# Reordering the opening and the shared latent of a two-layer decoder step

**Profile.** One profiled execution on the slowest core, in us unless ns is written; L12 is line 12 of the kernel. 1 busy time (PEld: TensorE's weight loads), 2 busy tenths in 40 slices (PEclk: granted clock), 3 DMA queues, 4 the chain that ended last, 5 costly groups with the idle time before them and its releaser, 6 DMA issues.

```text
span 2607.7 us, 45688 instructions
## 1 busy us (share of the span) xinstructions
PE 2407.7 (92%) x19640; PEld 2270.4 (87%) x19640; DVE 1230.6 (47%) x2232; ACT 651.6 (25%) x808; POOL 56.2 (2%) x83
## 2 busy tenths in 40 slices
PE   4999999899998599999997999999787779999999
PEld 2999999898987599999996999999566459999999
DVE  2544344465657754434454443445455325543443
ACT  2222122322223132211232222113333223221213
POOL 2000000000000000000000000000000100000000
PEclk8999999899999699999998999999898989999999
DMA  7343352433333034434332443322212422222322
GB/s 256 130 161 130 129 162 86 157 115 118 127 124 114 30 113 164 147 104 153 124 97 85 166 158 104 98 67 72 67 42 89 162 81 81 83 83 93 97 73 73
DMA packets 317324, 294.42 MB, mean 113 GB/s; under 512 B 15613, under 2 KB 290132, under 8 KB 316160
## 3 DMA queue, kind: packets, MB, share of 16 engines
q1 hardware_dynamic: 310336, 258.28, 30.7%
q0 software_dynamic: 6848, 34.11, 3.5%
HBM read 284.83 MB, written 7.51 MB: 112 GB/s over the span
## 4 chain that ended last, share of the span: by engine, by line
PE 87%; DVE 7%; ACT 3%; issue 1%; DMA 1%; POOL 1%; SPq 0%; DVEq 0%; ACTq 0%; POOLq 0%
PE ps L686 24%; PE ps L688 24%; PE ps L687 23%; PE ps L717 3%; PE ps L961 2%; PE ps L1230 1%; ACT w_hi L1366 1%; PE ps L1251 1%; DVE w_lo L1754 1%; PE ps L1272 1%; DVE rstd L2067 1%; PE ps L1200 1%; PE ps L1181 1%; PE ps L997 1%; PE ps L1182 1%
## 5 line engine op out<-in xcount | busy, mean ns | idle before, releaser
L686 PE MATMUL ps<-hn_hi,w_hi 128*128 128x260 f32 (+1 forms) x2608 | 765.1, 293 | 17.7 <-DVE z L2146 5.6
L688 PE MATMUL ps<-hn_hi,w_lo 128*128 128x260 f32 (+1 forms) x2608 | 748.2, 287 | 0.0
L687 PE MATMUL ps<-hn_lo,w_hi 128*128 128x260 f32 (+1 forms) x2608 | 747.9, 287 | 0.0
L1754 DVE TENSOR_TENSOR w_lo<-raw,w_hi 128x2048 fp32r<-128x2048 f32 (+5 forms) x200 | 380.9, 1907 | 372.6 <-ACT w_hi L1366 363.9
L686 PEld LDWEIGHTS ps<-hn_hi,w_hi 128*128 128x128 f32 x2608 | 500.6, 192 | 36.9 <-issue 25.8
L687 PEld LDWEIGHTS ps<-hn_lo,w_hi 128*128 128x128 f32 x2608 | 502.4, 193 | 0.1
L688 PEld LDWEIGHTS ps<-hn_hi,w_lo 128*128 128x128 f32 x2608 | 500.3, 192 | 0.0
L1366 ACT ACTIVATE w_hi<-raw 128x2048 fp32r<-128x2048 f32 (+4 forms) x193 | 318.9, 1654 | 602.6 <-DMA raw<-in_w_ffn_gu 403.0
L686 PE MATMUL ps<-hnb_hi,w_hi 128*128 128x260 f32 (+1 forms) x1456 | 416.5, 286 | 1.0 <-ACT ckn L1612 0.6
L688 PE MATMUL ps<-hnb_hi,w_lo 128*128 128x260 f32 (+1 forms) x1456 | 415.8, 286 | 0.0
L687 PE MATMUL ps<-hnb_lo,w_hi 128*128 128x260 f32 (+1 forms) x1456 | 413.6, 284 | 0.0
(11 more groups left out here) (364 smaller groups left out, 2798.3 us busy)
## 6 DMA issues: line engine op xcount, KB each, us to landing
raw<-in_w_ffn_gu SPq DMA_DIRECT2D x176, 512.0 KB
raw<-in_w_ada SPq DMA_DIRECT2D x144, 512.0 KB
raw<-in_w_ffn_down SPq DMA_DIRECT2D x96, 384.0 KB
raw<-in_hg_w_in SPq DMA_DIRECT2D x32, 512.0 KB
raw<-in_w_ffn_down SPq DMA_DIRECT2D x32, 256.0 KB
raw<-in_kv_w_ada SPq DMA_DIRECT2D x16, 512.0 KB
ss<-in_state_hgrn POOLq DMA_DIRECT2D x8, 512.0 KB, 7.0
out<-ss POOLq DMA_DIRECT2D x8, 512.0 KB, 3.4
```

What stands on the lines that cost most here:

```text
L686: pe.matmul(out, wh, xh[:, half], start=start, stop=False)
L687: pe.matmul(out, wh, xl[:, half], start=False, stop=False)
L688: return pe.matmul(out, wl, xh[:, half], start=False, stop=stop)
L1754: ins = dve.tensor_tensor(w_lo[r][:, c], raw[r][:, c], w_hi[:, r, c], ALU.subtract)
```

**Timings so far.**

| | before |
|---|---|
| time, median of 3 runs | 2610.51 us (2606.09 to 2611.65) |
| time of the profiled execution | 2609.33 us |
| its span | 2607.7 us |
| mean granted TensorE clock | 0.960 |
| PE busy | 2407.7 us (92%) |
| DVE busy | 1230.6 us (47%) |
| ACT busy | 651.6 us (25%) |
| chain that ended last: PE, DVE, ACT, issue, DMA | 87%, 7%, 3%, 1%, 1% |

**Task.**

```python
sc = silu(c)
mods = (sc @ w_ada[l] + b_ada[l]).reshape(Bn, 3, 3, D)[:, :, :, None, :]
def mod(y, j):
    return rmsnorm(y, g_norm[l, j]) * (1 + mods[:, j, 1]) + mods[:, j, 0]
x = x + 0.5 * mods[:, 0, 2] * swiglu(mod(x, 0), w_ffn_gu[l, 0], w_ffn_down[l, 0])
...
# shared_kv, ahead of the second layer
h = rmsnorm(x, kv_g_norm) * (1 + scale[:, None]) + shift[:, None]
z = h @ kv_w_down
return rmsnorm(z[..., :KV_RANK], kv_g_latent), rope(z[..., KV_RANK:], pos)
```

**Modification.** The slabs of the first scale are loaded and multiplied ahead of those of the first shift. The conditioning vectors and constants signal a semaphore of their own (`s_c`), and TensorE starts its modulation products on that one. SyncE, not GpSimd, loads x, behind the first four slabs. VectorE makes the page indices after the first feed-forward, not before it. Squares of x and scaled x are made between the two groups of modulation products, all squares before all scaled chunks. Between the layers, TensorE goes from the latent's products into the next feed-forward; norm, rotation and rows follow piece by piece, one behind each of its first four pairs of chunk and modulation slab, through the function passed as `beside`. The rows get four buffers and other PSUM banks. The diff is cut; left out are the arguments `beside` that some functions gain, the tiles that squares, roots and rows use, and two semaphore counts.

```diff
@@ -514,9 +516,13 @@
-            for j in range(ADA_FIRST):
+            for j in (1, 0):
                 for s in range(ADA_S):
                     ada(ada_v[0], j * D, s)
+                if j:
+                    for t in range(4):
+                        sp.dma_start(xr[:, t, :], a["x_prompt"][0, t * P:(t + 1) * P, :]).then_inc(s_xin, 16)
+                    sp.dma_start(xs[:], a["x_sample"].rearrange("b s d -> (b s) d")).then_inc(s_xin, 16)
             ffn(0, 0, ada_v[0], ADA_FIRST * D)
@@ -573,9 +579,9 @@
             pool.sem_inc(st_free, 1)
-            pool.dma_start(cst[:], a["consts"][:, 0:K_COMB]).then_inc(s_in, 16)
-            pool.dma_start(cr[0:1, :], a["c_prompt"]).then_inc(s_in, 16)
-            pool.dma_start(cr[1:SEQS, :], a["c_sample"]).then_inc(s_in, 16)
+            pool.dma_start(cst[:], a["consts"][:, 0:K_COMB]).then_inc(s_c, 16)
+            pool.dma_start(cr[0:1, :], a["c_prompt"]).then_inc(s_c, 16)
+            pool.dma_start(cr[1:SEQS, :], a["c_sample"]).then_inc(s_c, 16)
             rows_of = lambda v: v.rearrange("(c p) -> c p", p=P)
@@ -587,9 +593,6 @@
             pool.dma_start(vrow[V_LB:NVEC, :], a["hg_lb"].rearrange("l (c p) -> (l c) p", p=P)).then_inc(s_in, 16)
-            for t in range(4):
-                pool.dma_start(xr[:, t, :], a["x_prompt"][0, t * P:(t + 1) * P, :]).then_inc(s_xin, 16)
-            pool.dma_start(xs[:], a["x_sample"].rearrange("b s d -> (b s) d")).then_inc(s_xin, 16)
             pool.dma_start(lmask[:], a["level_masks"]).then_inc(s_tab, 16)
@@ -856,6 +859,8 @@
                             ada(m)
+                            if beside is not None and half == 0:
+                                beside(m)
                         due = True
@@ -1022,9 +1027,14 @@
-            pe.wait_ge(s_in, 16 * 13)
+            pe.wait_ge(s_c, 16 * 3)
             for c in range(KD):
-                pe.transpose(ps[:, 4, c * SEQS:(c + 1) * SEQS], cr[:, c * P:(c + 1) * P], ident[0:SEQS, 0:SEQS])
+                mm = pe.transpose(ps[:, 4, c * SEQS:(c + 1) * SEQS], cr[:, c * P:(c + 1) * P], ident[0:SEQS, 0:SEQS])
+            mm.then_inc(start_t, 1)
+            pe.wait_ge(start_c, 1)
+            for s in range(ADA_S):
+                ada(s)
+            pe.wait_ge(s_in, 16 * 10)
             pe.transpose(ps[:, 5, 0:NVEC], vrow[:], ident[0:NVEC, 0:NVEC])
@@ -1037,13 +1047,13 @@
             for c in range(KD):
-                mm = pe.transpose(ps[:, 7, c * NS:(c + 1) * NS], xs[:, c * P:(c + 1) * P], ident[0:NS, 0:NS])
+                mm = pe.transpose(ps[:, 4, 128 + c * NS:128 + (c + 1) * NS], xs[:, c * P:(c + 1) * P], ident[0:NS, 0:NS])
             mm.then_inc(x_t, 1)
+            ada_comb()
+            for s in range(ADA_S):
+                ada(s)
+            ada_comb()
             pe.wait_ge(x_placed, KD + 1)
-            for _ in range(ADA_FIRST):
-                for s in range(ADA_S):
-                    ada(s)
-                ada_comb()
             ffn(0, 0, hn_hi, hn_lo, hidden_a)
@@ -1069,26 +1079,38 @@
             T.add("slot")
-            pe.wait_ge(z_read, 2)
-            sum_squares(RK, 1)
             pe.wait_ge(z_read, 3)
-            pe.wait_ge(z_ready, 3)
-            for t in range(2):
-                mm = pe.matmul(pair[0][:, t, :], rot, zr[:, t * HT:(t + 1) * HT], start=True, stop=True)
-            mm.then_inc(z_done, 1)
-            pe.wait_ge(lat_done, 1)
-            pe.wait_ge(rope_done, 1)
-            for t in range(5):
-                b = 6 + t % 2
+
+            def latent_rows(t):
+
                 if t >= 2:
...
                 s, n = (slice(t * P, (t + 1) * P), P) if t < 4 else (slice(NP, NT), NS)
+                o = ps[0:n, 4 + t % 2, :]
                 for r in range(RK):
-                    pe.transpose(ps[0:n, b, r * P:(r + 1) * P], z[:, r, s], ident)
-                pe.transpose(ps[0:n, b, KV:KV + ROPE], kr2[0:ROPE, s], ident[0:ROPE, 0:ROPE]).then_inc(nat_t, 1)
-
+                    pe.transpose(o[:, r * P:(r + 1) * P], z[:, r, s], ident)
+                pe.transpose(o[:, KV:KV + ROPE], kr2[0:ROPE, s], ident[0:ROPE, 0:ROPE]).then_inc(nat_t, 1)
+
+            def latents(m):
+
+                if m == 0:
+                    sum_squares(RK, 2, tq)
+                elif m == 1:
+                    pe.wait_ge(z_ready, 3)
+                    pe.wait_ge(lat_done, 1)
+                    for t in range(2):
+                        mm = pe.matmul(pair[2][:, t, :], rot, zr[:, t * HT:(t + 1) * HT], start=True, stop=True)
+                    mm.then_inc(z_done, 1)
+                elif m == 2:
+                    pe.wait_ge(rope_done, 1)
+                    for t in range(2):
+                        latent_rows(t)
+                else:
+                    for t in range(2, 5):
+                        latent_rows(t)
+
+            ffn(1, 0, hnb_hi, hnb_lo, hidden_b, False, latents)
             pe.wait_ge(nat_read, 5)
-            ffn(1, 0, hnb_hi, hnb_lo, hidden_b, False)
@@ -1568,12 +1592,14 @@
             act.activation(low[:, 0, :], low[:, 0, :], ACT.Sigmoid).then_inc(low_done, 1)
-            for _ in range(ADA_FIRST):
-                for s in range(ADA_S):
-                    ada(s)
+            for s in range(ADA_S):
+                ada(s)
             for c in range(KD):
                 x_square(c, (x_placed, KD + 1))
+            for c in range(KD):
                 scaled(c, hn_hi)
+            for s in range(ADA_S):
+                ada(s)
             ffn(0, 0, hn_hi)
@@ -1601,16 +1627,19 @@
             act.wait_ge(z_ready, 2)
-            squares(RK, lambda c: z[:, c, :])
-            take_root(RK, 1)
-            for t in range(5):
-                act.wait_ge(nat_t, t + 1)
-                if t in (2, 3):
-                    act.wait_ge(nat_out[t % 2], 32)
-                n = P if t < 4 else NS
-                dst = nat[:, t % 2, :] if t < 4 else ckn[:]
-                act.activation(dst, ps[0:n, 6 + t % 2, 0:KV + ROPE], ACT.Copy).then_inc(nat_read, 1)
-            ffn(1, 0, hnb_hi, False)
+            squares(RK, lambda c: z[:, c, :], tq)
+
+            def latents(m):
+
+                if m == 0:
+                    take_root(RK, 2, tn[:, 1, :])
+                for t in {2: (0, 1), 3: (2, 3, 4)}.get(m, ()):
+                    act.wait_ge(nat_t, t + 1)
+                    n = P if t < 4 else NS
+                    dst = nat[:, t, :] if t < 4 else ckn[:]
+                    act.activation(dst, ps[0:n, 4 + t % 2, 0:KV + ROPE], ACT.Copy).then_inc(nat_read, 1)
+
+            ffn(1, 0, hnb_hi, False, latents)
@@ -1799,17 +1828,26 @@
-            def modulation(base, gain, xh, xl):
+            def factors(base, gain):
                 dve.wait_ge(mods_added, T.at("comb"))
+                T.add("norm")
                 dve.scalar_tensor_tensor(amod[:], mods[:, base + KD:base + 2 * KD, :], 1.0,
...
                                          ).then_inc(amod_done, 1)
-                T.add("norm")
+                dve.wait_ge(amod_done, T.at("norm"))
+
+            def shifts(base, xh, xl):
+
+                dve.wait_ge(mods_added, T.at("comb"))
                 prompt = mods[:, base:base + KD, 0:1]
...
                 split_act(prompt.broadcast_to([P, KD, 2]), xh[:, :, NT:NX], xl[:, :, NT:NX])
-                dve.wait_ge(amod_done, T.at("norm"))
+
+            def modulation(base, gain, xh, xl):
+
+                factors(base, gain)
+                shifts(base, xh, xl)
@@ -1910,6 +1948,8 @@
                             ada_slot()
+                            if beside is not None and half == 0:
+                                beside(n * ADA_S + m)
                             due = fresh = None
@@ -2093,14 +2133,9 @@
                 split_lo()
-            dve.wait_ge(s_in, 16 * 13)
+            dve.wait_ge(s_c, 16 * 3)
             dve.tensor_copy(ident_r[:], ident)
             dve.tensor_reduce(sel[:], ident.rearrange("p (g h) -> p h g", g=CG)[:, 0:H, :], AX_X, ALU.add)
-            dve.wait_ge(s_pt, 16 * SUB)
-            dve.wait_ge(lane_done, 1)
-            link(dve.tensor_scalar(lane[:], lane[:], SUB - 1, None, ALU.bitwise_and))
-            link(dve.tensor_scalar(pt_sb[:], pt_sb[:], float(SUB), None, ALU.mult))
-            dve.tensor_tensor(idx[:], pt_sb[:], lane[:].broadcast_to([P, NS]), ALU.add).then_inc(idx_ready, 1)
             dve.wait_ge(start_c, 2)
@@ -2108,19 +2143,27 @@
             dve.wait_ge(x_t, KD + 1)
-            dve.tensor_copy(x[:, :, NP:NT], ps[:, 7, 0:KD * NS].rearrange("p (c s) -> p c s", c=KD)).then_inc(x_placed, 1)
+            dve.tensor_copy(x[:, :, NP:NT], ps[:, 4, 128:128 + KD * NS].rearrange("p (c s) -> p c s", c=KD)).then_inc(x_placed, 1)
             dve.wait_ge(start_c, 4)
+            for _ in range(ADA_S):
+                ada_slot()
+            add_mods(C_L0 + 8)
+            factors(C_L0, V_NORM)
+            for c in range(KD - 1):
+                add_square(c)
+            for c in range(KD):
+                scaled(c, hn_hi, hn_lo)
```

(94 more changed lines are left out.)

**Outcome.** New time over old: 0.9903, so faster.

The kernel after the change takes 2584.62 us (median of 4 runs, 2583.31 to 2586.55) against 2611.01 us before: the ratio is 0.9903, with a 95% interval of 0.9891 to 0.9914. That is 26.4 us less. The forecast was 2580 us with 2566 to 2594 as its range.

What follows compares the result with a forecast made beforehand. The prediction took TensorE's waiting, not weights in the long stages, to bound the kernel: 2610.5 us less 15 for the opening and 15 for the latents gives 2580 us, range 2566 to 2594.

Steps and rivals of the forecast that it cites:

- The latents: Between the layers: 20 us of mostly waiting TensorE moves between chunks, about 5 us of work stays; gain about 15 us.
- 1 back from the clock: Between the layers: about 1 us comes back since TensorE's clock doesn't fall.
- That VectorE had room: Norm, rotation and rows move between the next mixer's chunks, where VectorE is busy 8.2 of 20 us.
- The opening: Kernel start: first gate/up slab 12 us earlier than 52.2, split's end near 47, steady matmuls at 57, 15 us gained.
- the sum: Kernel start: about 13 MB up to the first gate/up slab, at 324 GB/s, take 40 us.
- The even rate: Kernel start: all loads up to the first gate/up slab move at the first stretch's 324 GB/s.
- The page table held up the opening before: Kernel start before: TensorE did nothing useful until inputs had landed and VectorE passed the page table, at 26.5 us.
- The way to the other side: Opening and latents: x 6.5 us later drags the opening, VectorE delays gate/up reads; about 2617 us; slower 0.02.

**Why the prediction was right, with one term too large.**

The prediction said that TensorE's waits come straight off the end, in two separate stretches, 15 us from each, from 2610.5 to 2580 us. The time is 2584.62 us, within the range and 4.6 us above its centre. **The main cause of the measured gain is the one named: TensorE waits less at those two places.** The gap between the layers fell from 19.7 us to nothing, and the first modulation slab of the first feed-forward moved from 77.98 to 67.70 us. With the latent part alone the kernel took 2594.78 us, 16.7 us less than before, and with the opening alone 2599.77 us, 11.7 us less.

- *The latents: 20 us of waiting, 5 of work that stays, 1 back from the clock, 15 in all.* Right in mechanism and size. The gap between the last latent chunk and the next feed-forward's first matmul fell from 19.7 us to nothing. The first chunk no longer starts at the half clock, and up to the first modulation slab the lead (how much earlier an instruction runs than before) grew by a further 1.7 us. Before, the clock had fallen while TensorE waited, and the matmuls came every 0.21 us until 1408 us and every 0.12 after that; columns: us, busy (count) PE, PEld, DVE, ACT, POOL; clock, DMA share, GB/s:

```profile
1396.00:1405.00 9.00, 5.33 (x19) 2.90 (x20) 2.03 (x5) 2.95 (x6) 4.11 (x8) 0.50 0.17 55
```

  Then 5.5 us are given back, about what TensorE itself spends on sums (2.0 us), rotation (1.1) and five sets of rows (about 0.57 each). The net is 15.9 us. That VectorE had room is right too, though barely: 11.2 of 13 us busy where the norm is made.

- *The opening: the first gate/up slab lands at 40 us by its bytes, ScalarE's squares and scaled chunks put the split's end at 47 and the start of steady matmuls, 71.85 before, at 57, a gain of 15 us.* This term was mis-sized: the gain was 10.3 us, the split ended at 51.2 us (ScalarE's half at 48.9, and VectorE's 2.3 us behind it), and that point came at about 61.6. The step that failed is that the gate/up slab's bytes, at an even 324 GB/s, were taken as what bounds the start. What bounded it was x: its last piece landed only at 28.1 us, and transposes, squares, scaled chunks and split follow from it in one unbroken chain, while the slab, landed at 42.4 us, lay ready for 4.7 us. That the landing of x is the cause was shown by holding back the level masks, the page table and the states until x was in: x landed 7.3 us earlier, and the kernel took 2578.56 us. The opening's lead was then 16.6 us, and only there was the gate/up slab, landed at 41.4 us, waited for, as the sum had it.

- *The even rate.* As a mean up to the slab's landing it held: 326 GB/s over 42.4 us, beside the 324 and 40 of the sum. For x it did not. From 16 to 20 us the engines moved 129 GB/s, with packets of the page table on one queue and x on the other. With only the page table moved behind x, the rate in that stretch was 401 GB/s, x landed 3.4 us earlier, and the kernel took 2582.17 us. The rest of the 7.3 us came with masks and states held back too. The trace of before had a sign of it: from 20 to 24 us, when its page table was under way, its engines moved 115 GB/s.

- *The page table held up the opening before.* Right: with nothing changed but the page indices made later, the kernel took 2605.13 us, and the first modulation slab of the feed-forward came 6.4 us earlier, beside 10.3 for the whole change to the opening. The other 3.9 us are the rest of that change less the later landing of x. In the kernel with masks, page table and states behind x, where x lands at 20.8 us as in the one with the indices moved, that slab comes another 10.2 us earlier (61.34 and 71.58). The rest of the change was not taken apart further.

- *The way to the other side: x, now behind four slabs, comes later and drags the chain, and the latent work delays VectorE's reads.* The first half happened: x came at 28.1 us, where it had been at 20.8 with GpSimd loading it. It cost less than the gain, as by then the scale slabs were used and nothing of the page table stood between x and its placing. The second half did not happen: TensorE was busy for 13.0 of the 13 us in which VectorE made the norm.

- *Given back later.* The profiled run lost 1.0 us in the rest of the first layer and 2.5 us in the attention of the prompt in the second layer; the prediction had neither. The first loss is not tied to the change: with the latent part alone, whose first layer is that of before, it was 0.8 us. The second is in all four profiles with the new latent part, always 2.5 us, and at that place neither with the opening alone nor with only the page indices moved (that one lost 2.5 us to a lower clock further on). Windows of this attention, before and after:

```profile
1841.50:1920.00 78.50, 66.85 (x390) 53.85 (x390) 39.02 (x116) 28.82 (x65) 2.01 (x2) 0.96 0.19 63
```

```profile
1816.20:1897.30 81.10, 69.40 (x390) 56.65 (x390) 39.12 (x116) 28.85 (x65) 2.02 (x2) 0.92 0.19 61
```

  The same 390 matmuls took 2.6 us longer at a lower mean clock (0.92 instead of 0.96), with VectorE and ScalarE as busy as before. The loss goes with the new latent part and takes a sixth of its 15.9 us; why the clock is lower there was not tried and stays open.

**What to carry to other kernels.**

When loads are reordered at the start of a kernel, list for each compute engine the tile it needs next, and follow the chain from the landing of the last small one, here x; a sum of bytes over a rate gives the landing of the bytes (40 us forecast, 42.4 measured) and not the start of the work behind them. A load of tiny packets can cost its neighbours on other queues far more than its bytes (here x landed 3.4 us later), so issue it behind what is urgent, and let no engine wait for it in order before it must. Norms and rotations between two large stages can go between the next stage's chunks if the next stage doesn't need them: count what TensorE itself still does for them, and the busy share of the engine that gets them.

**What the hardware showed.**

The page table's packets took 2.6% of the DMA engines' time, and while they went through beside x the whole rate was 129 GB/s for 4 us, at a busy share of 0.41 and with data still outstanding on the other queue; with the table moved behind x it was 401 GB/s in that stretch. The loss is not a fixed price: behind x, the same packets went through beside weight slabs at 371 GB/s with masks and states loaded before them, and at 128 GB/s with the masks ahead and the states behind. Nor does it need a second queue: before the change, the engines moved 115 GB/s from 20 to 24 us, when only GpSimd's queue was at work. Why the engines stood idle is open.

TensorE's granted clock was at the half (1.2 GHz) while it waited in the opening, 0.50 from 20 to 28 us. It was 0.53 while the transposes of x ran, from 28 to 34 us, and 0.50 again from 51 to 57.5 us, after a wait of 9.7 us: the feed-forward's first matmuls took 0.21 us each until 57.5 us, then 0.12. Before the change it was no better: 0.50 from 55 to 66.7 us.
